# Copying the softmax denominators one place later on ScalarE in windowed attention

## The chip, the cores and the metric

The kernel runs on one core of a Trainium2 chip. The metric is the device time of one execution in microseconds, the median of several runs. Engines are named as in the profile: PE (TensorE matmul; PEld its weight loads), DVE (VectorE), ACT (ScalarE), POOL (GpSimd), SP (SyncE, which issues the weight loads here). Each engine works its own list of instructions in order; they meet only through semaphores.

## The reference

Two layers over 1024 latent tokens and 256 context tokens, model width 1024, all in float32. A layer normalizes and modulates its tokens, projects them once into the inputs of four branches (windowed attention, short convolution, bidirectional retention, 2-D Fourier), gates and projects each branch, merges them, and adds the result to the stream. The change touches only the attention branch: 8 heads of width 64 with 2 key/value heads, query blocks of 128 tokens, each block looking at itself, its two neighbours and all context tokens, with a learned sink logit in the softmax:

```
s_loc = einsum("bnqkgd,bnjkd->bnkgqj", qb, kb) * scale      # 3 blocks of 128 keys, band mask
s_ctx = einsum("bnqkgd,bjkd->bnkgqj", qb, kc) * scale       # 256 context keys
p = softmax(concatenate([s_loc, s_ctx, sink_l], axis=-1))
o = einsum(p[local], vb) + einsum(p[context], vc)
...
total += gates[i] * ((ys[i] * silu(zs[i])) @ w_os[i])        # i = 0 is attention
```

The context tokens have their own, unwindowed attention in the first layer.

## The kernel before

The program is written by hand, one list of instructions for each engine, with the order on each engine fixed by the source. Matrix products are done in split float32: each operand is a high part and a low remainder (`_hi`, `_lo`), and products are sums of two or three matmuls. Outside attention PE works through weight units of 128x512 that SP loads, ACT splits into a high part (line 1114) and POOL into a low part (line 556).

Attention is one loop over pairs. A pair is one query block of 128 tokens and two heads; the latent stream of a layer has 8 blocks times 4 head pairs, so 32 pairs, the context stream of the first layer has 8 pairs. The loop runs on four engines at once, each skewed by some iterations. In iteration g:

- PE (line 758 on): scores of the first head of pair g; products of probabilities and values for pair g-3 (chunks 0 and 1); scores of the second head of pair g; values chunk 2 of pair g-3; `turn_over(g-2)` (line 793, transposes the reciprocal denominators of pair g-2 into bank 6 of PSUM, columns 256 to 383); then `turn(g-1, 2)`, `turn(g-1, 0)`, `turn(g-1, 1)` (line 803), which transpose the probabilities of pair g-1 into PSUM in three chunks, up to 8 at a time of 128x128. Chunk 2 lies in bank 6 too, columns 0 to 255.
- DVE (line 1817 on): `low(g-2, 2)`, `maximum(2g)` (row maximum of the first head's scores), `low(g-2, 0)`, `one_over(g-1)` (reciprocal), `low(g-2, 1)`, `maximum(2g+1)`, and in even iterations `add_halves`. `low` (line 1840) subtracts the high part of a chunk from PSUM to get the low part.
- ACT (line 1259 on): `exps(2g)` (exponentials of the first head and their sum), in even iterations `low_half`, `save(g-1, 2)` (the high part of chunk 2), `save_over(g-2)` (line 1291, copies the turned reciprocals from bank 6 to SBUF), `exps(2g+1)`, `save(g-1, 0)`, `save(g-1, 1)`.
- POOL (line 578 on): `widen(g)` spreads the reciprocals, and in even iterations `gated` multiplies reciprocals, attention output and gate of two pairs.

The first and the last block of the latent stream have one neighbour only: 4 blocks of keys instead of 5, so their chunk 2 is empty and no `save`, `low` or `turn` of chunk 2 is issued for them. Blocks 1 to 6 have one (a 128x256 piece). The context stream has chunk 0 alone.

Four waits tie the copied reciprocals to the rest. `save_over` waits for `over_turned` (and from the fifth pair on for `weighed` of POOL). PE's `turn_over(g-2)` waits until the reciprocals of pair g-3 are saved. POOL's `gated` waits for two saved pairs. And DVE's `low(g, 2)` has this:

```
if c == 2 and g:
    eng.wait_ge(sem["over_saved"], saved + g)
```

so that the subtraction of chunk 2 of pair g starts only when the reciprocals of pair g-1 have been saved; it stands at the head of DVE's iteration.

Of the kernel before, what the change touches and what calls it, by code (L numbers as in the profile page):

```python
# [154 lines left out]
def trunk(nc, a, out):  # L155

    with ExitStack() as ctx:
# [241 lines left out]
        def chunk(p, qb, c):  # L399

            return max(min(key_blocks(p, qb) - 2 * c, 2), 0)

        def heads_of(g):

            return slice(2 * (g % 2), 2 * (g % 2) + 2)

        def turned_chunk(c, blocks):

            return ps[:, 4 + c, 0:blocks * 2 * P].rearrange("p (j h n) -> p j h n", h=2, n=P)
# [22 lines left out]
        def attention_steps(p):  # L432

            return [(qb, 2 * pair + hh) for pair in range(HEADS // 2) for qb in range(p.NT) for hh in range(2)]
# [667 lines left out]
        def _(eng):  # L1102
# [10 lines left out]
            def act(dst, src, func=ACT.Copy, **kw):  # L1113
                return eng.activation(dst, src, func, **kw)  # L1114
# [144 lines left out]
            def attention(p):  # L1259
                steps = attention_steps(p)  # L1260

                def width(qb):
                    return 0 if p.ctx else (3 - (qb == 0) - (qb == p.NT - 1)) * P

                def sink_column(n):

                    h = steps[n][1]
                    act(ps[:, 2 * (n % 2) + 1, CTX:CTX + 1], sink[:, h:h + 1]).then_inc(
                        sem["sink_col"], tally.up("sink_col"))

                def exps(n):
                    qb, h = steps[n]
                    L, c, k = width(qb), 2 * (n % 2), n % 4
                    eng.wait_ge(sem["max"], tally.take("max"))
                    s_view = ps[:, c:c + 2, :].rearrange("p a n -> p (a n)")[:, 512 - L:513 + CTX]
                    eng.activation(prob[:, n % 4, 0:L + CTX + 1], s_view, ACT.Exp, bias=soft[:, k, 0:1], scale=1.0,  # L1276
                                   accum_out=soft[:, k, 1:2]).then_inc(sem["prob"], tally.up("prob"))
                    if n + 2 < len(steps) and (n + 2) // 2 % p.NT == 0:
                        eng.wait_ge(sem["prob"], tally.now("prob"))
                        sink_column(n + 2)  # L1280

                weighed = tally.now("weighed")

                def save(g, c):
                    blocks = chunk(p, steps[2 * g][0], c)
                    if blocks:
                        eng.wait_ge(sem[f"pT_turned{c}"], tally.take(f"pT_turned{c}"))
                        eng.activation(pT_hi[:, 2 * c:2 * c + blocks, heads_of(g), :], turned_chunk(c, blocks), ACT.Copy).then_inc(  # L1288
                            sem[f"pT_high{c}"], tally.up(f"pT_high{c}"))

                def save_over(g):

                    eng.wait_ge(sem["over_turned"], tally.take("over_turned"))
                    if g > 3:
                        eng.wait_ge(sem["weighed"], weighed + g // 2 - 1)
                    act(over[p.s][:, g % 4, :], ps[:, 6, 2 * P:3 * P]).then_inc(sem["over_saved"], tally.up("over_saved"))

                def low_half():

                    eng.wait_ge(sem["pv"], tally.take("pv"))  # L1300
                    if tally.now("out_sum"):
                        eng.wait_ge(sem["out_sum"], tally.now("out_sum"))
                    tally.skip("out_sum", 1)
                    eng.activation(o_low[:, :, :].rearrange("p h n -> p (h n)"), ps[HD:P, 7, :],
                                   ACT.Copy).then_inc(sem["out_low"], tally.up("out_low"))

                eng.activation(kc[:, :, 0, :], kd_c[:, :, :], ACT.Copy).then_inc(sem["act_own"], tally.up("act_own"))
                eng.activation(vc[:, :, :, 0, :], v_c[:, :, :].rearrange("p t (k d) -> p t k d", k=2),
                               ACT.Copy).then_inc(sem["a_split_high"], tally.up("a_split_high"))  # L1310
                sink_column(0)
                sink_column(1)
                pairs = len(steps) // 2
                for g in range(pairs + 3):
                    if g < pairs:
                        exps(2 * g)
                    if g > 2 and g % 2 == 0:
                        low_half()
                    if 0 < g <= pairs:
                        save(g - 1, 2)  # L1320
                    if 1 < g <= pairs + 1:
                        save_over(g - 2)
                    if g < pairs:
                        exps(2 * g + 1)
                    if 0 < g <= pairs:
                        save(g - 1, 0)
                        save(g - 1, 1)
                tally.skip("weighed", pairs // 2)

# [178 lines left out]
            for p in passes:  # L1508
# [25 lines left out]
                tile_range(p, A_Z, B_U)  # L1534
                stage_end(eng, tally, "act")
                attention(p)
                stage_end(eng, tally, "act")
                eng.dma_start(r_tab[:, :, :], a["ret"]).then_inc(sem["ret_in"], tally.up("ret_in", 16))
# [667 lines left out]
```

## Time and profile before

| what | value |
|---|---|
| median of 3 runs | 2722.34 us (2715.86 to 2727.31) |
| the profiled execution, its own time | 2722.34 us |
| its span, first to last instruction | 2720.4 us |
| mean granted TensorE clock | 0.973 |
| busy share of the span: PE, PEld, DVE, ACT, POOL | 94%, 78%, 41%, 41%, 46% |
| context attention, first layer | about 97 to 122 us |
| latent attention, first layer | about 548 to 671 us |
| latent attention, second layer | about 1732 to 1858 us |

The span is the time between the first and last instruction; 1.94 us of the execution lie around it. The share of an engine is an average over stages that are bound by different things, so the attention windows have to be read by themselves. In a timeline, a row is the start of an instruction, its duration, the engine and line, and what it writes and reads; in square brackets stands how long the engine had been idle before it and which engine ended that. An instruction can start before the one ahead of it on its engine has written its last result, so the distance from start to start is a little shorter than the duration shown.

### The profile page before, as it was taken

Reading aid. Unit: us, or ns where it says so; the run is one execution under the profiler, and the core shown is the slowest. Engines: PE = TensorE matmul, PEld = TensorE weight load, DVE = VectorE, ACT = ScalarE, POOL = GpSimd, SP = SyncE. Lnnn points to the kernel's source line nnn. Section 1 sums busy time; section 2 is a strip of 40 time slices with the busy share of each in tenths; the row PEclk is TensorE's granted clock in tenths of the full one; section 3 lists DMA queues with packets and bytes.
Section 4 is the critical chain, followed back from the end, with each engine's and each line's share of the span. In section 5 each row is a group of like instructions: output and inputs, shape, how many; then the busy total and the mean of one; then the engine's idle time right before and its main releaser. Section 6 shows DMA issues by size and latency. Waiting matters only on the chain.

```text
span 2720.4 us, 40081 instructions
## 1 busy us (share of the span) xinstructions
PE 2549.5 (94%) x13081; PEld 2133.3 (78%) x13081; DVE 1121.1 (41%) x1660; ACT 1128.5 (41%) x2341; POOL 1240.3 (46%) x1016
## 2 busy tenths in 40 slices
PE   7888977999999989999999989999999899999997
PEld 2787966799888767777888867898888688888886
DVE  2443336387254323223343366482434233333332
ACT  2734554287221454434433343594214433343332
POOL 1556972223222268865655442122213455555553
PEclk9888998999999999999999989999999999999999
DMA  5345661100121045544433431001211333344333
GB/s 232 98 118 163 189 199 60 47 1 10 50 62 34 29 141 160 158 132 132 144 112 107 146 112 43 20 1 36 63 38 34 97 112 108 111 132 147 111 109 120
DMA packets 392337, 266.46 MB, mean 98 GB/s; under 512 B 16262, under 2 KB 361494, under 8 KB 390682
## 3 DMA queue, kind: packets, MB, share of 16 engines
q1 hardware_dynamic: 379552, 231.26, 28.7%
q10 hardware_dynamic: 12668, 33.67, 3.5%
q8 instruction: 70, 1.15, 0.2%
q14 instruction: 47, 0.39, 0.0%
HBM read 255.42 MB, written 9.45 MB: 97 GB/s over the span
## 4 chain that ended last, share of the span: by engine, by line
PE 76%; issue 9%; POOL 7%; DVE 5%; ACT 2%; DMA 1%; POOLq 0%; ACTq 0%; DVEq 0%; SPq 0%
PE ps L655 73%; POOL w_lo L556 7%; PE ps L814 2%; DVE softmax_stats L1828 1%; DVE norm_tmp L1723 0%; DVE x_post L2129 0%; DVE a_probT_lo L1578 0%; DVE hT_lo L1578 0%; PE ps L687 0%; DMA w_ada<-in_w_ada 0%; DVE r_prev L1928 0%; PE ps L754 0%; DVE a_out_sum L1578 0%; PE ps L800 0%; DVE x_post L1682 0%
## 5 line engine op out<-in xcount | busy, mean ns | idle before, releaser
L556 POOL TENSOR_TENSOR w_lo<-w_raw,w_hi 128x512 fp32r<-128x512 f32 x834 | 1126.3, 1361 | 1110.1 <-ACT w_hi L1114 1101.4
L655 PE MATMUL ps<-hT_hi,w_hi 128*128 128x512 f32 (+1 forms) x2528 | 952.6, 377 | 53.0 <-POOL w_lo L556 29.1
L1114 ACT ACTIVATE w_hi<-w_raw 128x512 fp32r<-128x512 f32 x834 | 518.9, 629 | 1031.8 <-PE ps L655 867.0
L655 PE MATMUL ps<-hT_lo,w_hi 128*128 128x512 f32 (+1 forms) x2528 | 937.7, 371 | 0.0
L655 PE MATMUL ps<-hT_hi,w_lo 128*128 128x512 f32 (+1 forms) x2528 | 937.5, 371 | 0.0
L655 PEld LDWEIGHTS ps<-hT_hi,w_hi 128*128 128x128 f32 x2528 | 486.7, 193 | 150.1 <-POOL w_lo L556 31.3
L655 PEld LDWEIGHTS ps<-hT_hi,w_lo 128*128 128x128 f32 x2528 | 486.5, 192 | 79.8
L655 PEld LDWEIGHTS ps<-hT_lo,w_hi 128*128 128x128 f32 x2528 | 487.3, 193 | 75.9
L1578 DVE TENSOR_TENSOR merge_tmp<-merge_tmp,ps 128x512 f32<-128x512 f32 (+1 forms) x160 | 101.6, 635 | 698.9 <-PE ps L655 426.3
L1578 DVE TENSOR_TENSOR merge_tmp<-merge_tmp 128x512 f32<-128x512 f32 (+1 forms) x120 | 165.0, 1375 | 4.1
L655 PE MATMUL ps<-yT_hi,w_hi 128*128 128x512 f32 (+1 forms) x400 | 147.6, 369 | 2.5 <-DVE yT_lo L1578 2.4
L655 PE MATMUL ps<-yT_lo,w_hi 128*128 128x512 f32 (+1 forms) x400 | 147.1, 368 | 0.0
L655 PE MATMUL ps<-yT_hi,w_lo 128*128 128x512 f32 (+1 forms) x400 | 147.0, 368 | 0.0
L1828 DVE TENSOR_REDUCE softmax_stats<-ps 128x1 f32<-128x641 f32 (+2 forms) x144 | 107.2, 745 | 35.2 <-PE ps L655 34.3
L655 PE MATMUL ps<-w_hi,total_hi 128*128 128x512 f32 x288 | 112.6, 391 | 3.0 <-POOL w_lo L556 2.3
L1276 ACT ACTIVATE a_prob<-ps,softmax_stats 128x641 f32<-128x641 f32 (+2 forms) x144 | 106.6, 740 | 20.5 <-DVE softmax_stats L1828 18.7
L1578 DVE TENSOR_TENSOR a_probT_lo<-ps,a_probT_hi 128x512 fp32r<-128x512 f32 (+1 forms) x184 | 111.6, 611 | 6.2 <-ACT a_probT_hi L1288 3.4
L655 PE MATMUL ps<-w_hi,total_lo 128*128 128x512 f32 x288 | 112.1, 389 | 0.0
L655 PE MATMUL ps<-w_lo,total_hi 128*128 128x512 f32 x288 | 112.1, 389 | 0.0
L587 POOL COPY a_one_over<-softmax_stats 128x128 f32<-128x128 f32 x64 | 18.7, 292 | 198.0 <-DVE softmax_stats L1838 198.0
L1288 ACT ACTIVATE a_probT_hi<-ps 128x512 fp32r<-128x512 f32 (+1 forms) x184 | 92.4, 541 | 10.4 <-PE ps L814 9.3
L814 PE MATMUL ps<-ident,a_prob 128*128 128x128 f32 x640 | 86.3, 279 | 4.6 <-DVE a_probT_lo L1578 4.4
(252 smaller groups left out, 2859.2 us busy)
## 6 DMA issues: line engine op xcount, KB each, us to landing
w_raw<-in_w_in SPq DMA_DIRECT2D x512, 256.0 KB, 2.9
w_raw<-in_w_o_rest SPq DMA_DIRECT2D x120, 256.0 KB, 2.9
w_raw<-in_w_out SPq DMA_DIRECT2D x80, 256.0 KB, 2.8
w_ada<-in_w_ada SPq DMA_DIRECT2D x8, 1536.0 KB, 9.3
w_raw<-in_w_ada SPq DMA_DIRECT2D x48, 256.0 KB, 2.8
w_raw<-in_w_o_attn SPq DMA_DIRECT2D x40, 256.0 KB, 2.9
w_raw<-in_dft_x SPq DMA_DIRECT2D x32, 256.0 KB, 2.8
gate_row<-gate_rows ACTq DMA_DIRECT2D x5, 512.0 KB, 3.6
```

The source lines that it names most:

```text
L556: eng.tensor_tensor(w_lo[:, r, :], raw[:, r, :], w_hi[:, r, :].bitcast(F32), ALU.subtract).then_inc(sem["w_split"], tally.up("w_split"))
L587: eng.tensor_copy(over_cols[p.s][:, g % 2, :].rearrange("p (h d) -> p h d", d=HD), soft[:, heads_of(g), 2:3].to_broadcast([P, 2, HD])).the ...
L655: return eng.matmul(dst, lhsT, rhs, start=start, stop=stop)
L814: last = eng.transpose(dst[:, j, hh, :], prob[:, 2 * (g % 2) + hh, w], ident[:, :])
L1114: return eng.activation(dst, src, func, **kw)
L1276: eng.activation(prob[:, n % 4, 0:L + CTX + 1], s_view, ACT.Exp, bias=soft[:, k, 0:1], scale=1.0, accum_out=soft[:, k, 1:2]).then_inc(sem[ ...
L1288: eng.activation(pT_hi[:, 2 * c:2 * c + blocks, heads_of(g), :], turned_chunk(c, blocks), ACT.Copy).then_inc(sem[f"pT_high{c}"], tally.up( ...
L1578: return eng.tensor_tensor(dst, x, y, op)
L1828: eng.tensor_reduce(soft[:, n % 4, 0:1], view, AX.X, ALU.max, negate=True).then_inc(sem["max"], tally.up("max"))
```

## The change

In ACT's list for attention, `save_over(g-2)` moves from behind `save(g-1, 2)`, ahead of `exps(2g+1)`, to behind `save(g-1, 0)`, ahead of `save(g-1, 1)`. No instruction, wait or DMA is added or removed, and no other engine's list changes.

```diff
                     if 0 < g <= pairs:
                         save(g - 1, 2)
-                    if 1 < g <= pairs + 1:
-                        save_over(g - 2)
                     if g < pairs:
                         exps(2 * g + 1)
                     if 0 < g <= pairs:
                         save(g - 1, 0)
+                    if 1 < g <= pairs + 1:
+                        save_over(g - 2)
+                    if 0 < g <= pairs:
                         save(g - 1, 1)
```

ACT's list in the latent attention of the first layer before the change, for a pair whose chunk 2 is not empty. Here `a_prob` is what `exps` writes, `a_probT_hi` is `save` (128x256 is chunk 2, 128x2x256 are chunks 0 and 1), `a_one_over_rows` is `save_over`:

```order
L1304 ACTIVATE a_out_low<-ps 64x512 [waits out_sum,pv]
L1288 ACTIVATE a_probT_hi<-ps 128x256 [waits pT_turned2]
L1114 ACTIVATE a_one_over_rows<-ps 128x128 [waits weighed,over_turned]
L1276 ACTIVATE a_prob,softmax_stats<-ps,softmax_stats 128x641 [waits max]
L1288 ACTIVATE a_probT_hi<-ps 128x2x256 [waits pT_turned0]
L1288 ACTIVATE a_probT_hi<-ps 128x2x256 [waits pT_turned1]
```

The same stretch of ACT's list after the change:

```order
L1304 ACTIVATE a_out_low<-ps 64x512 [waits out_sum,pv]
L1288 ACTIVATE a_probT_hi<-ps 128x256 [waits pT_turned2]
L1276 ACTIVATE a_prob,softmax_stats<-ps,softmax_stats 128x641 [waits max]
L1288 ACTIVATE a_probT_hi<-ps 128x2x256 [waits pT_turned0]
L1114 ACTIVATE a_one_over_rows<-ps 128x128 [waits weighed,over_turned]
L1288 ACTIVATE a_probT_hi<-ps 128x2x256 [waits pT_turned1]
```

The copy of the reciprocals now stands behind the second head's exponentials and behind the copy of chunk 0.

DVE's list, the same before and after, at the head of an iteration. `a_probT_lo` is `low`, `TENSOR_REDUCE` is `maximum`, `RECIPROCAL` is `one_over`; the first row is `low` of chunk 2 with its wait for the saved reciprocals:

```order
L1578 TENSOR_TENSOR a_probT_lo<-ps,a_probT_hi 128x256 [waits over_saved,pT_high2]
L1828 TENSOR_REDUCE softmax_stats<-ps 128x1 [waits score]
L1578 TENSOR_TENSOR a_probT_lo<-ps,a_probT_hi 128x2x256 [waits pT_high0]
L1838 RECIPROCAL softmax_stats<-softmax_stats 128x2 [waits over_wide,prob]
L1578 TENSOR_TENSOR a_probT_lo<-ps,a_probT_hi 128x2x256 [waits pT_high1]
L1828 TENSOR_REDUCE softmax_stats<-ps 128x1 [waits score]
```

Nothing moved here; both maxima for which ACT's exponentials wait stand behind the row that waits for the copied reciprocals.

## Rows read from the trace of the kernel before

**Rows 1.** The page, part 1: busy time of each engine over the span.

```profile
PE 2549.5 (94%) x13081; PEld 2133.3 (78%) x13081; DVE 1121.1 (41%) x1660; ACT 1128.5 (41%) x2341; POOL 1240.3 (46%) x1016
```

**Rows 2.** Windows over the three attention stretches: length, busy by engine, PEclk, DMA.

```profile
97.00:122.00 25.00, 18.76 (x103) 15.58 (x104) 15.49 (x40) 19.06 (x61) 7.12 (x15) 0.79 0.07 20
550.00:671.00 121.00, 119.70 (x946) 115.58 (x945) 106.82 (x212) 106.69 (x265) 31.30 (x63) 0.99 0.01 1
1732.00:1858.00 126.00, 123.73 (x958) 119.44 (x957) 108.17 (x214) 108.69 (x270) 31.44 (x63) 0.97 0.01 1
```

**Rows 3.** Chain that ended last, first layer's latent attention: start, length, work.

```profile
588.81 1.14 PE ps L814 x10
...
618.86 1.13 PE ps L814 x10
```

**Rows 4.** Timeline of DVE, one full iteration and the next one's first instruction.

```profile
594.31 0.42 DVE L1578 TENSOR_TENSOR a_probT_lo<-ps,a_probT_hi 128x256 fp32r<-128x256 f32 x1
594.65 0.81 DVE L1828 TENSOR_REDUCE softmax_stats<-ps 128x1 f32<-128x641 f32 x1
595.39 0.68 DVE L1578 TENSOR_TENSOR a_probT_lo<-ps,a_probT_hi 128x512 fp32r<-128x512 f32 x1
595.98 0.16 DVE L1838 RECIPROCAL softmax_stats<-softmax_stats 128x2 f32<-128x2 f32 x1
596.06 0.67 DVE L1578 TENSOR_TENSOR a_probT_lo<-ps,a_probT_hi 128x512 fp32r<-128x512 f32 x1
596.65 0.81 DVE L1828 TENSOR_REDUCE softmax_stats<-ps 128x1 f32<-128x641 f32 x1
597.51 0.42 DVE L1578 TENSOR_TENSOR a_probT_lo<-ps,a_probT_hi 128x256 fp32r<-128x256 f32 x1
```

**Rows 5.** Timeline of ACT, the same iteration and the start of the next.

```profile
597.14 0.27 ACT L1114 ACTIVATE a_one_over_rows<-ps 128x128 f32<-128x128 f32 x1
597.50 0.80 ACT L1276 ACTIVATE a_prob<-ps,softmax_stats 128x641 f32<-128x641 f32 x1
...
598.28 1.07 ACT L1288 ACTIVATE a_probT_hi<-ps 128x512 fp32r<-128x512 f32 x2
...
599.30 0.80 ACT L1276 ACTIVATE a_prob<-ps,softmax_stats 128x641 f32<-128x641 f32 x1
...
600.32 0.59 ACT L1304 ACTIVATE a_out_low<-ps 64x512 f32<-64x512 f32 x1
```

**Rows 6.** Timeline of ACT: the copy that DVE's row of 605.12 waited for.

```profile
604.75 0.27 ACT L1114 ACTIVATE a_one_over_rows<-ps 128x128 f32<-128x128 f32 x1
```

**Rows 7.** Timeline of DVE: first and last `low` of chunk 2 in three head pairs.

```profile
556.16 0.41 DVE L1578 TENSOR_TENSOR a_probT_lo<-ps,a_probT_hi 128x256 fp32r<-128x256 f32 x1
575.08 0.42 DVE L1578 TENSOR_TENSOR a_probT_lo<-ps,a_probT_hi 128x256 fp32r<-128x256 f32 x1 [0.20 <-ACT a_one_over_rows L1114]
586.76 0.42 DVE L1578 TENSOR_TENSOR a_probT_lo<-ps,a_probT_hi 128x256 fp32r<-128x256 f32 x1
605.12 0.42 DVE L1578 TENSOR_TENSOR a_probT_lo<-ps,a_probT_hi 128x256 fp32r<-128x256 f32 x1 [0.19 <-ACT a_one_over_rows L1114]
616.80 0.42 DVE L1578 TENSOR_TENSOR a_probT_lo<-ps,a_probT_hi 128x256 fp32r<-128x256 f32 x1
```

**Rows 8.** Timeline of ACT at the first `low` of chunk 2.

```profile
557.06 1.07 ACT L1288 ACTIVATE a_probT_hi<-ps 128x512 fp32r<-128x512 f32 x2
```

**Rows 9.** Timeline of DVE at the end of the loop.

```profile
665.19 0.42 DVE L1578 TENSOR_TENSOR a_probT_lo<-ps,a_probT_hi 128x256 fp32r<-128x256 f32 x1 [0.19 <-ACT a_one_over_rows L1114]
666.33 0.69 DVE L1578 TENSOR_TENSOR a_probT_lo<-ps,a_probT_hi 128x512 fp32r<-128x512 f32 x1 [0.72 <-ACT a_probT_hi L1288]
```

**Rows 10.** Windows elsewhere: PE busy and the granted clock, columns as before.

```profile
152.00:156.00 4.00, 2.08 (x18) 1.87 (x16) 3.20 (x7) 0.62 (x2) 0.00 (x0) 1.00 0.36 102
156.00:160.00 4.00, 2.59 (x12) 2.59 (x13) 3.00 (x3) 1.84 (x5) 3.91 (x4) 0.51 0.23 66
176.00:188.00 12.00, 9.58 (x80) 8.75 (x78) 5.46 (x13) 4.70 (x11) 8.04 (x7) 1.00 0.36 103
```

## The prediction

> **What bounds the kernel now.** I read the busy shares first [rows 1]: PE is at work for 94% of the span and every other engine for under half of it, so the whole kernel is PE's. That mean says nothing about the stage that the change touches, so next come the windows [rows 2]. In the first layer's latent attention PE is busy for 119.70 of 121 us, but DVE (106.82) and ACT (106.69) are busy for 88% too: this stage is nearly balanced between three engines, unlike the rest. The chain of waits says who sets the pace: it runs along PE from one block of transposes to the next, and the same place in the pattern comes back from 588.81 to 618.86 [rows 3], 30.05 us for 8 pairs, 3.76 us a pair. What waits there are lies within it; windows and chain leave PE only 1.3 us idle in the first layer and 2.3 us in the second [rows 2]. The last view is the timeline of DVE and ACT, since a chain shows who was late and not how near the next one was.
>
> In the timeline one DVE iteration starts with `low` of chunk 2 and its six instructions stand one behind the other [rows 4]. From start to start: 0.34 (`low` 2), 0.74 (`maximum`), 0.59 (`low` 0), 0.08 (`one_over`), 0.59 (`low` 1); the second `maximum` lasts 0.81. The next `low` 2 starts at 597.51. ACT's copy of the reciprocals ran from 597.14 to 597.41 [rows 5]. It is ready 0.10 us before DVE starts, just what the signal takes: at 604.75 + 0.27 = 605.02 the copy ended, and the row that waited for it by name started at 605.12 [rows 6, 7]. So DVE's wait for the copy has no slack in this iteration, and bites already where the profile names it.
>
> **The change, part by part.** Nothing is added or removed: 64 copies in the two latent attentions and 8 in the context one keep their 0.27 us. PE's, DVE's, POOL's and SP's lists are the same, and no DMA is moved. What moves is the moment at which a copy is done, and who waits for it.
>
> *The gain.* `exps(2g+1)` no longer has the copy in front. It can start earlier by at most the copy's 0.27 us, and only where it doesn't wait for DVE's second `maximum`. At 597.50 it does wait: that maximum ended at 596.65 + 0.81 = 597.46 [rows 4, 5]. Where it doesn't, PE is still the one that sets the end, so all that could come back is PE's idle time, 3.6 us over both layers. The lower bound of this part is 0, the upper -3.6 us. I take 0.
>
> *The loss.* The copy now stands behind `exps(2g+1)` and `save(g-1, 0)`, and the first thing in DVE's next iteration waits for it. Queued behind that waiting `low` 2 are both maxima of the iteration, and ACT's exponentials wait for the maxima. That closes a ring through one iteration:
>
> - DVE, from the start of `low` 2 to the end of the second `maximum`: 0.34 + 0.74 + 0.59 + 0.08 + 0.59 + 0.81 = 3.15 us [rows 4];
> - the signal from DVE to ACT: 597.46 to 597.50, 0.04 [rows 4, 5];
> - ACT, `exps(2g+1)` to the start of `save(g-1, 0)`: 598.28 - 597.50 = 0.78 [rows 5];
> - `save(g-1, 0)` to the next start: the two saves together take 1.07 and one of them 0.59 (a single row of a half copy, the `low_half` of as many columns at 600.32), so 0.48 [rows 5];
> - the copy, 0.27, and the signal back to DVE, 0.10 [rows 6, 7].
>
> Together 4.82 us. Before, the copy lay ahead of `exps(2g+1)`, so DVE's next iteration didn't wait for the exponentials of this one, and PE's 3.76 us decided. The ring doesn't care how early a pair began; each pass costs 4.82 us. ACT's other work fits beside it: from the start of `low` 2, `exps(2g)` can begin after 0.34 + 0.81 + 0.04 = 1.19, then come about 1.0 for it (599.30 to 600.32 [rows 5], the largest such distance that I see), 0.6 for `low_half` and 0.3 for `save` of chunk 2, which ends at 3.1, just under the 3.19 at which `exps(2g+1)` becomes due. PE's 3.76 us fits too, with 1.06 us of idle time a pair.
>
> *How many passes.* Blocks 1 to 6 of the 8 in a head pair have a chunk 2. So there are 6 such `low` in a group of 8 pairs and 5 full passes between them: 5 x 4.82 = 24.1 us (the last of them has narrower scores and is a little shorter; I leave that). Before, first to last took 605.12 - 586.76 = 18.36 us, and in the first group 575.08 - 556.16 = 18.92 [rows 7]. The way from the last of one group to the first of the next, over the two edge blocks, took 616.80 - 605.12 = 11.68 [rows 7]. There the ring is open, because DVE has no `low` 2 to issue, and PE and ACT set the pace again; I keep 11.68, with 0.3 to either side.
>
> *Sum for one layer.* The first `low` 2 started at 556.16. It must now wait for a copy behind the save that started at 557.06 [rows 8]: 557.06 + 0.48 + 0.27 + 0.10 = 557.91, +1.75. First group: 24.1 - 18.92 = +5.18. Three more groups: 3 x (24.1 - 18.36) = +17.22. At the end of the loop, 1.14 us passed between the last `low` 2 and `low` 0, 0.72 of them idle behind a save that will by then be done [rows 9]; that distance falls to 0.34, -0.80. Together +23.35. The second layer has the same 32 pairs at the same spacing, so +46.7 for both.
>
> *Context attention.* It has no chunk 2, so no `low` waits and the ring isn't there. PE's `turn_over` waits for the copy of the pair before, which comes later but still ahead of the next iteration's transposes. PE is busy for 18.76 of 25 us there [rows 2], a wait could be short and not hidden. Bounds: 8 copies earlier out of the way of the exponentials, -2.2 us, and 8 waits as long as the copy, +2.2. I take 0.
>
> *What rests on it.* The profiled execution took 2722.34 us (its span 2720.4 and 1.94 around it), which is also the median. 2722.3 + 46.7 = 2769.0 us.
>
> *The clock.* PE will be busy for about 3.76 of 4.82 us, 78%, in most of 250 us. In the trace before, 9.58 busy of 12 us (80%) went at a granted clock of 1.00, while 2.08 of 4 us (52%) was followed by 0.51, the 1.2 GHz level [rows 10]. By the nearest row the clock stays at 2.4 GHz, and I add nothing. The Trainium skill (TensorE: Matmul & The Clock Gate, Part 1) says that the array runs throttled by default and that activity releases it. By that rule a stage that had PE saturated and now leaves it waiting in each pair is one where the slow level can appear; the trace agrees as far as the 52% row goes, and the 80% row speaks against it here.
>
> **The rivals.**
>
> *The clock falls as well.* For it: the new idle time, and 0.79 in the context attention, which has PE busy for 75% [rows 2]. Against: the 80% row. At 1.2 GHz PE needs up to 2 x 3.76 = 7.5 us a pair and is the bound again. If it is low for a fifth of the two stages, some 55 of 280 us, each of those us yields 4.5/7.5 of the work (4.5 being about the mean of 4.82 and the quicker edge pairs), so 55 x 0.4 = 22 us more: 2791; at a tenth, 2780.
>
> *The delay is paid once in a group, not in each pair.* DVE's `low` 2 would start late by 597.50 + 0.78 + 0.48 + 0.27 + 0.10 - 597.51 = 1.6 us and the engines then run skewed by that much at the old pace. This needs slack in the ring that I can't find, since `maximum` stands behind the wait and ahead of the exponentials. 8 groups x 1.6 = 13: 2735.
>
> *Not slower.* PE hides it all: if the copy still comes before DVE is ready, or DVE finds `low` 2 free, the stage stays PE's 3.76 us a pair, and the earlier exponentials give back some of PE's 3.6 us. Place: the head of DVE's iteration. It decides if the copy ends 0.10 us ahead of DVE's turn, and in [rows 4, 5] it has no slack at all to give while it moves back by 0.78 + 0.48 us. 2719 to 2722.
>
> *The change doesn't do what it says.* ACT's list shows the copy moved in all three attentions; I give this nothing.
>
> **How the numbers follow.** Forecast 0.73, its own range 2760 to 2778 (0.3 at each of six crossings, 0.1 at each of 40 passes, context 2 either way, first and last pass). Clock 0.13, once a group 0.09, not slower 0.05. The range 2752 to 2787 holds the forecast, the lighter half of the clock case, and a sum with a third of the passes partly covered; it leaves out the rest. About 0.5% (13.6 us, so 2736) is what a measurement of this kernel tells from no change. Once a group falls within it: half of its chance and most of the 0.05 give same 0.09; slower 0.90; faster 0.01, for PE's idle time in the stages is 0.13% of the whole.
>
> **What would show each step.** In the changed kernel's profile: DVE's idle time ahead of `low` of chunk 2, put down to ACT's copy of the reciprocals, grows from single rows of 0.2 us to about 1 us in each of 46 or so rows. Two `low` 2 inside a group stand 4.8 us apart, and the last of one group and the first of the next stay near 11.7. Both latent windows grow by about 23 us with DVE's and ACT's busy time unchanged, and nothing outside them moves. The clock there reads 0.97 or more. The prediction is wrong if the spacing stays under 4.3 us, if the wait shows on ACT or PE instead of DVE, or if time moves in the projection, retention or merge stages.

## Result and profile after

The changed kernel takes 2765.49 us (median of 4 runs, 2764.65 to 2768.68) against 2719.1 us before (median of 4 in the same comparison, 2714.12 to 2727.31). The ratio is 1.017 with a 95% interval of 1.0141 to 1.0199: 46.4 us slower. The forecast was 2769.0, its own range 2760 to 2778. One execution of experiment 6, of 7053.43 us, was disturbed for a reason that is not known, and the ratio there leaves it out.

The page of the changed kernel, parts 1 and 4 and three groups of part 5:

```profile
PE 2563.7 (93%) x13081; PEld 2125.6 (77%) x13081; DVE 1119.7 (41%) x1660; ACT 1128.9 (41%) x2341; POOL 1239.2 (45%) x1016
...
PE 69%; issue 9%; DVE 9%; POOL 6%; ACT 5%; DMA 1%; POOLq 0%; ACTq 0%; DVEq 0%; SPq 0%
...
L1276 ACT ACTIVATE a_prob<-ps,softmax_stats 128x641 f32<-128x641 f32 (+2 forms) x144 | 106.3, 738 | 78.8 <-DVE softmax_stats L1829 77.0
L1579 DVE TENSOR_TENSOR a_probT_lo<-ps,a_probT_hi 128x512 fp32r<-128x512 f32 (+1 forms) x184 | 111.4, 610 | 66.0 <-ACT a_one_over_rows L1114 64.0
L814 PE MATMUL ps<-ident,a_prob 128*128 128x128 f32 x640 | 102.4, 283 | 28.2 <-DVE a_probT_lo L1579 26.5
```

The same three groups on the page of the kernel before:

```profile
L1276 ACT ACTIVATE a_prob<-ps,softmax_stats 128x641 f32<-128x641 f32 (+2 forms) x144 | 106.6, 740 | 20.5 <-DVE softmax_stats L1828 18.7
L1578 DVE TENSOR_TENSOR a_probT_lo<-ps,a_probT_hi 128x512 fp32r<-128x512 f32 (+1 forms) x184 | 111.6, 611 | 6.2 <-ACT a_probT_hi L1288 3.4
L814 PE MATMUL ps<-ident,a_prob 128*128 128x128 f32 x640 | 86.3, 279 | 4.6 <-DVE a_probT_lo L1578 4.4
```

The shares of part 1 are those of [rows 1] within a point: the engines do the same work. PE's busy time reads 14 us higher for the same list of instructions; the 640 transposes alone read 102.4 us instead of 86.3. Probably a matmul whose successor has to wait shows more of its own duration; no run tests that. The change is in part 5, behind the last bar: idle time, and what ended most of it. DVE sat idle ahead of `a_probT_lo` (`low`) for 64.0 us until ACT's copy of the reciprocals was done, in all 48 rows of chunk 2; before, ACT's saves ended most of its 6.2 us. ACT sat idle ahead of its exponentials for 77.0 us until DVE's maxima were done (18.7 before), and PE ahead of its transposes for 26.5 us until DVE's `low` was done (4.4 before). The three add up to far more than the 46 us lost, because they are stations of one ring and overlap.

The same windows as in [rows 2], of the changed kernel:

```profile
97.00:122.00 25.00, 19.38 (x102) 15.66 (x103) 15.62 (x40) 18.54 (x60) 6.74 (x15) 0.79 0.06 19
550.00:671.00 121.00, 107.73 (x799) 96.39 (x797) 90.20 (x181) 91.17 (x227) 24.97 (x51) 1.00 0.00 1
1732.00:1858.00 126.00, 110.20 (x760) 97.68 (x759) 80.47 (x160) 86.70 (x210) 23.84 (x46) 0.97 0.02 5
```

In the second and third row all engines got less done in the same time, and PEclk hasn't fallen. The third row must be read with care: the second layer's stage now begins some 16 us later, at 1744.50. From the first copy of the context keys (line 1308) to the last `low_half` (line 1304) the stages take:

| stage | before | after | difference |
|---|---|---|---|
| context attention | 26.32 | 26.72 | +0.40 |
| latent attention, first layer | 127.86 | 151.86 | +24.00 |
| latent attention, second layer | 129.00 | 151.66 | +22.66 |

The two latent stages give 46.7 us. The span of the profiled execution grew by only 40.7 us (2761.1 against 2720.4): what lies outside the three stages was 6.4 us shorter in this one execution (40.7 - 0.4 - 46.7), with a granted clock of 0.96 against 0.90 from 123 to 300 us. Over the profiles of all eight kernels that clock reads between 0.89 and 0.96, and 0.96 also with the copy taken off ACT (experiment 6), so I don't put it down to the change. The medians, 46.4 apart, agree with the stages.

A group is the 8 pairs of one head pair, one after the other. DVE's timeline of the changed kernel, the first two `low` of chunk 2, then the last of the same group and the first of the next group; these answer to [rows 7]:

```profile
553.99 0.43 DVE L1579 TENSOR_TENSOR a_probT_lo<-ps,a_probT_hi 128x256 fp32r<-128x256 f32 x1 [1.68 <-ACT a_one_over_rows L1114]
558.81 0.42 DVE L1579 TENSOR_TENSOR a_probT_lo<-ps,a_probT_hi 128x256 fp32r<-128x256 f32 x1 [1.68 <-ACT a_one_over_rows L1114]
...
577.95 0.42 DVE L1579 TENSOR_TENSOR a_probT_lo<-ps,a_probT_hi 128x256 fp32r<-128x256 f32 x1 [1.80 <-ACT a_one_over_rows L1114]
590.03 0.42 DVE L1579 TENSOR_TENSOR a_probT_lo<-ps,a_probT_hi 128x256 fp32r<-128x256 f32 x1 [0.90 <-ACT a_one_over_rows L1114]
```

Two neighbours stand 4.82 us apart, to the hundredth the sum of the ring. The wait in brackets is 1.68 in one iteration and 0.90 in the next, because `add_halves` (0.78 from start to start) fills part of it in the even ones. The spacing doesn't care: it is 4.82 in both.

The chain that ended last in the changed kernel, one pass of the ring (start, length, work). Before, this chain ran along PE [rows 3]:

```profile
626.42 0.81 DVE softmax_stats L1829
627.23 0.60 DVE a_probT_lo L1579
627.83 0.07 DVE softmax_stats L1839
627.90 0.59 DVE a_probT_lo L1579
628.49 0.74 DVE softmax_stats L1829
629.23 0.02 issue
629.25 0.03 ACT a_prob L1276
629.28 0.67 issue
629.95 0.19 ACT a_prob L1276
630.14 0.49 ACT a_probT_hi L1288
630.63 0.17 ACT a_one_over_rows L1114
```

It shows the ring station by station: maximum, `low` 0, reciprocal, `low` 1, maximum, then on ACT the exponentials (the 0.67 of issue lies within them), the save of chunk 0 and the copy, and back to `low` 2 at 630.89. PE isn't in it.

### The profile page after: what moved, and what is told of

It is laid out like the page before. It is cut to its first block, busy times and chain, and to the rows that moved or that the text cites. A ratio compares the mean times of both kernels' runs of the same rounds, so it can differ in the third digit from the quotient of the medians.

```text
span 2761.1 us, 40081 instructions
## 1 busy us (share of the span) xinstructions
PE 2563.7 (93%) x13081; PEld 2125.6 (77%) x13081; DVE 1119.7 (41%) x1660; ACT 1128.9 (41%) x2341; POOL 1239.2 (45%) x1016
## 4 chain that ended last, share of the span: by engine, by line
PE 69%; issue 9%; DVE 9%; POOL 6%; ACT 5%; DMA 1%; POOLq 0%; ACTq 0%; DVEq 0%; SPq 0%
PE ps L655 68%; POOL w_lo L556 6%; DVE a_probT_lo L1579 3%; DVE softmax_stats L1829 3%; ACT a_probT_hi L1288 1%; ACT a_prob L1276 1%; PE ps L814 0%; DVE x_post L2130 0%; DVE norm_tmp L1724 0%; PE ps L687 0%; DVE hT_lo L1579 0%; ACT a_one_over_rows L1114 0%; DMA w_ada<-in_w_ada 0%; DVE r_prev L1929 0%; PE ps L754 0%
## 5 line engine op out<-in xcount | busy, mean ns | idle before, releaser
L814 PE MATMUL ps<-ident,a_prob 128*128 128x128 f32 x640 | 102.4, 283 | 28.2 <-DVE a_probT_lo L1579 26.5
L587 POOL COPY a_one_over<-softmax_stats 128x128 f32<-128x128 f32 x64 | 18.7, 292 | 244.7 <-DVE softmax_stats L1839 244.7
L814 PEld LDWEIGHTS ps<-ident,a_prob 128*128 128x128 f32 x640 | 71.9, 144 | 50.3 <-issue 47.9
```

What stands on the lines that cost most here:

```text
L587: eng.tensor_copy(over_cols[p.s][:, g % 2, :].rearrange("p (h d) -> p h d", d=HD), soft[:, heads_of(g), 2:3].to_broadcast([P, 2, HD])).the ...
L814: last = eng.transpose(dst[:, j, hh, :], prob[:, 2 * (g % 2) + hh, w], ident[:, :])
```

## Experiments

Six kernels were run, each against the kernel before, which was timed anew for experiments 1 to 4 (2721.34 us) and for 5 and 6 (2717.84 us). Experiments 1 and 2 put the copy in other places on ScalarE, 3 and 5 keep the changed place and move DVE's waiting subtraction, 4 makes the change in the context attention alone, and 6 takes the copy off ScalarE. The diffs of 1, 2, 3 and 5 are against the changed kernel, those of 4 and 6 against the kernel before.

**1. The copy one place earlier: behind `exps(2g+1)`, ahead of both saves.**

```diff
                     if g < pairs:
                         exps(2 * g + 1)
+                    if 1 < g <= pairs + 1:
+                        save_over(g - 2)
                     if 0 < g <= pairs:
                         save(g - 1, 0)
-                    if 1 < g <= pairs + 1:
-                        save_over(g - 2)
-                    if 0 < g <= pairs:
                         save(g - 1, 1)
```

> ScalarE's copy of the reciprocals stands behind exps(2g+1) but ahead of both saves, in all attentions. Ring theory (each pass of the ring through one iteration is paid): the ring is shorter by one save, 4.82 - 0.48 = 4.34 us between two chunk 2 subtractions of a group; 40 passes x 0.48 = 19 us and two shorter entries of 0.5 less than the changed kernel, about 2745. Rival (the delay is paid once in a group): 8 x 0.48 = 4 us less, about 2761. Rival (PE hides what is left): back to about 2719.

Measured: 2747.85 us against 2721.34, ratio 1.0096 (1.0067 to 1.0126). The latent stages take 140.32 and 141.18 us, 24.6 us over those before and 22.0 less than the changed kernel. DVE's timeline, two neighbours inside a group:

```profile
559.90 0.42 DVE L1578 TENSOR_TENSOR a_probT_lo<-ps,a_probT_hi 128x256 fp32r<-128x256 f32 x1 [1.19 <-ACT a_one_over_rows L1114]
564.24 0.42 DVE L1578 TENSOR_TENSOR a_probT_lo<-ps,a_probT_hi 128x256 fp32r<-128x256 f32 x1 [0.42 <-ACT a_one_over_rows L1114]
```

4.34 us apart, as the ring without the save has it. The median is 3 us above the 2745 expected. Paid once in a group it would have been 2761; hidden by PE, 2719.

**2. The copy one place later: at the end of ACT's iteration.**

```diff
                     if 0 < g <= pairs:
                         save(g - 1, 0)
+                        save(g - 1, 1)
                     if 1 < g <= pairs + 1:
                         save_over(g - 2)
-                    if 0 < g <= pairs:
-                        save(g - 1, 1)
```

> The copy stands behind both saves, at the end of ScalarE's iteration, in all attentions. Ring theory: the ring is longer by one save, 4.82 + 0.48 = 5.30 us between two chunk 2 subtractions of a group; 40 x 0.48 + 1 = 20 us more than the changed kernel, about 2785. Rival (paid once in a group): 8 x 0.48 = 4 us more, about 2769. The clock may show below 0.97 in the attention windows if 30% idle time on PE is too much; then more than 2785.

Measured: 2791.2 us against 2721.34, ratio 1.0264 (1.0236 to 1.0292). The stages take 163.59 and 163.51 us, 23.6 more than the changed kernel. DVE's timeline and the window over the first layer's stage:

```profile
562.52 0.42 DVE L1578 TENSOR_TENSOR a_probT_lo<-ps,a_probT_hi 128x256 fp32r<-128x256 f32 x1 [2.16 <-ACT a_one_over_rows L1114]
567.83 0.42 DVE L1578 TENSOR_TENSOR a_probT_lo<-ps,a_probT_hi 128x256 fp32r<-128x256 f32 x1 [1.39 <-ACT a_one_over_rows L1114]
```

```profile
545.00:705.00 160.00, 135.24 (x956) 118.49 (x956) 107.50 (x214) 108.91 (x269) 30.92 (x63) 0.98 0.00 1
```

5.31 us apart, 5.30 expected; the median is 6 us above the 2785 expected. The granted clock reads 0.98 although PE is idle for a sixth of the window by its own record, so the clock has no part here either. Experiments 1 and 2 and the changed kernel lie on one line: each save put into the ring costs 0.48 us a pass and 22 to 24 us in all. That is about 3 to 4 us more than 40 passes give, because the way over the edge blocks grew by a save too: between the last `low` 2 of a group and the next group's first it is 11.59 us in experiment 1 (577.11 to 588.70), 12.08 in the changed kernel and 12.56 in experiment 2 (583.62 to 596.18). So did the way from the stage's first instruction to the first `low` 2.

**3. Less queued behind the wait: DVE's `low` 2 behind the first maximum.** The changed order on ACT stays.

```diff
-                    if 1 < g <= pairs + 1:
-                        low(g - 2, 2)
                     if g < pairs:
                         maximum(2 * g)
                     if 1 < g <= pairs + 1:
+                        low(g - 2, 2)
                         low(g - 2, 0)
```

> The changed kernel, and on DVE low(g-2, 2) with its wait moves behind maximum(2g). The copy itself is as late as in the changed kernel. Ring theory: the first maximum (0.74 us) is no longer inside the ring, 4.82 - 0.74 = 4.08 us between two chunk 2 subtractions; 40 x 0.74 = 30 us less than the changed kernel, about 2736. Rival (what costs is the lateness of the copy, for PE's turn_over or POOL, and not what is queued behind DVE's wait): no change, about 2765 or a little more, since the subtraction itself is not earlier.

Measured: 2741.41 us against 2721.34, ratio 1.0076 (1.0053 to 1.0099); stages 136.39 and 136.86. ACT's copies and DVE's timeline:

```profile
572.30 0.28 ACT L1114 ACTIVATE a_one_over_rows<-ps 128x128 f32<-128x128 f32 x1
...
576.40 0.28 ACT L1114 ACTIVATE a_one_over_rows<-ps 128x128 f32<-128x128 f32 x1
```

```profile
572.68 1.02 DVE L1579 TENSOR_TENSOR a_probT_lo<-ps,a_probT_hi 128x256 fp32r<-128x256 f32 x2
...
576.77 1.02 DVE L1579 TENSOR_TENSOR a_probT_lo<-ps,a_probT_hi 128x256 fp32r<-128x256 f32 x2
```

The first of each `x2` is `low` 2. It starts 0.10 us after the copy's end both times (572.58, 576.68) and the spacing is 4.09, 4.08 expected. No idle time is shown in brackets, because DVE was busy with the maximum until just then: the maximum that ends at 572.64 stands in parallel to the copy now, no longer behind it. In these rows both end within 0.1 us of each other, and the ring without the maximum only just decides: from the maximum's start to that of `low` 2 it is 0.87 and 0.84 us (571.81 to 572.68, 575.93 to 576.77) where [rows 4] have 0.74. The stages are 30.3 us shorter than the changed kernel's, as the ring has it (30). The medians are only 24.1 us apart, and this one is 5 us above the 2736 expected. 2.2 of the 5 stand in the kernel before too (2721.34 against 2719.1); for the rest the four executions, 2736.3 to 2748.68, spread too far to say. What costs is not that the copy is late, but which instructions stand between the wait and the exponentials.

**4. The changed order in the context attention alone.**

```diff
-                    if 1 < g <= pairs + 1:
+                    if 1 < g <= pairs + 1 and not p.ctx:
                         save_over(g - 2)
                     if g < pairs:
                         exps(2 * g + 1)
                     if 0 < g <= pairs:
                         save(g - 1, 0)
+                    if 1 < g <= pairs + 1 and p.ctx:
+                        save_over(g - 2)
+                    if 0 < g <= pairs:
                         save(g - 1, 1)
```

> The changed order in the 8 pairs of the context attention alone, the latent attentions as in the kernel before. Theory: nothing in the context attention waits longer than before, 2719 plus or minus 2 (within what can be measured). Rival: the move costs something on all 72 pairs alike, 8/72 of 46 us, 5 us more; the context attention's length in the trace, before 26.3 us from the first key copy to the last low_half, then reads 31.

Measured: 2718.45 us against 2721.34, ratio 0.9998 (0.9985 to 1.0012). The context attention took 26.84 us in this profile, 26.32 before. Nothing that can be measured; the 31 us of the rival is out. All of the change's loss that can be measured is in the latent stages.

**5. The ring made shorter than PE's pace: `low` 2 behind the maximum and behind `low` 0.** The changed order on ACT stays.

```diff
-                    if 1 < g <= pairs + 1:
-                        low(g - 2, 2)
                     if g < pairs:
                         maximum(2 * g)
                     if 1 < g <= pairs + 1:
                         low(g - 2, 0)
+                        low(g - 2, 2)
```

> The changed kernel, and on DVE low(g-2, 2) with its wait moves behind maximum(2g) and behind low(g-2, 0). The copy is as late as in the changed kernel. Ring theory: the ring is 4.09 (as measured with the subtraction second) less low 0's 0.60 = 3.49 us, under the 3.76 us of PE, so PE sets the pace again and nearly all of the loss is gone though the changed order on ScalarE stays: 2719 plus the 0.4 us at each crossing and a later entry, 2722, between 2717 and 2728. Rival (lateness costs in proportion, whatever the pace of PE): 40 x 0.6 = 24 us less than with the subtraction second, and no floor. Rival (PE's turn_over, which needs this subtraction, now waits for it instead): 2735 or more, with PE's wait for DVE ahead of turn_over in the trace.

Measured: 2729.53 us against 2717.84, ratio 1.0046 (1.0028 to 1.0063). The stages take 133.04 and 132.79 us, 37.7 less than the changed kernel, but 9.0 more than before. The 2722 expected was missed by 7 us, just outside the 2717 to 2728 given with it. The chain that ended last shows why:

```profile
590.35 0.06 issue
590.41 0.30 PE ps L800
590.71 1.11 PE ps L814 x10
591.82 2.82 PE ps L655 x20
594.64 0.12 PE ps L800
594.77 1.11 PE ps L814 x10
```

In this stretch it runs along PE again, so the ring through the copy no longer decides. But the first turn of the reciprocals (L800, `turn_over`) stands with 0.06 + 0.30 us in it, where it took 0.11 before the change. For that instruction PE's idle times are these; the kernel before has none ahead of it:

```profile
L800 PE MATMUL ps<-ident,a_one_over x64: 270/298/304, 550.2 to 1856.2; 128*128 128x128 f32 x64
...
  issue: 9.7, 29
  DVE a_probT_lo L1579: 2.5, 4
```

`turn_over` waits for the subtraction of chunk 2, which now comes third on DVE. DVE's timeline there, the second row being `low` 0 and `low` 2:

```profile
592.57 0.83 DVE L1829 TENSOR_REDUCE softmax_stats<-ps 128x1 f32<-128x641 f32 x1
593.31 1.01 DVE L1579 TENSOR_TENSOR a_probT_lo<-ps,a_probT_hi 128x512 fp32r<-128x512 f32 x2
```

From one `turn_over` to the next, 590.41 to 594.48 in PE's timeline, it is 4.07 us, where before the change four such steps took 3.85 on average (588.54 to 603.95). That is a second ring, shorter than the first one was: `turn_over`, transposes and scores on PE (2.16 us to the maximum's start), maximum and `low` 0 and subtraction on DVE (1.75, to 594.32), and 0.16 to the next `turn_over`. Over a whole group it gives 31.23 us (586.36 to 617.59) instead of the 30.05 before, 1.18 more, and 8 groups of that are 9.4 us, about the 9.0 measured. The prediction of 2722 missed it: it took the ring through the copy for the only one. The rival that named `turn_over` had the place right and the price too high (2735 or more). The second ring is read from these rows; no run tests it by itself.

**6. The copy taken off ScalarE: DVE copies the reciprocals itself, right behind `low` 2.** This is made from the kernel before; ACT's `save_over` and DVE's wait for it go. The three pieces shown are DVE's loop, DVE's `low` and ACT's loop; the function itself, with its waits for `over_turned` and `weighed`, moves to DVE as well.

```diff
                     if 1 < g <= pairs + 1:
                         low(g - 2, 2)
+                    if g > 2:
+                        save_over(g - 3)
                     if g < pairs:
                         maximum(2 * g)
...
-                        if c == 2 and g:
-                            eng.wait_ge(sem["over_saved"], saved + g)
...
-                    if 1 < g <= pairs + 1:
-                        save_over(g - 2)
                     if g < pairs:
                         exps(2 * g + 1)
```

> The kernel before, but DVE itself copies the reciprocals, right behind low 2, one iteration later than ScalarE did; ScalarE has no copy and DVE no wait for one. Ring theory: no ring is left, ScalarE is 0.27 us a pair freer, and PE's 3.76 us decides as before: 2719 plus or minus 5. Rival (DVE becomes the bound): DVE's iteration is 3.07 + 0.25 from start to start and 0.88 for add_halves in every second one, 3.76 on average and 4.2 in an even one, so up to 0.2 us a pair, 2732.

Measured: 2724.28 us against 2717.84, ratio 1.0022 (1.0011 to 1.0033). Its stages take 129.00 and 128.86 us, 1.0 us over those before together. No ring shows where DVE's subtraction waits for no copy, and DVE did not become the bound; but freeing ACT of 0.27 us a pair brought nothing, since PE set the pace. Of the 6 us by which the median is slower only 1 stands in the stages that were changed; where the rest lies I leave open.

One variant is not among these runs: the changed order with DVE's wait simply dropped. `low` 2 on DVE and the copy on ACT both read bank 6 of PSUM, and the wait is what keeps them apart. The Trainium skill (PSUM — Partial Sum Buffer, PSUM bank collisions raise a hardware error) says that two engines must not access one bank in the same partitions at once, reads against reads included; no run here shows it. Experiments 3, 5 and 6 break the ring in ways that keep them apart.

## Why the prediction was right, and where its terms missed

**The bound before.** Nearly balanced engines with PE ahead, and a wait for the copy without slack: the change put 1.26 us of work ahead of the copy and the wait became the bound. Experiment 5 confirms PE's role from the other side: with the ring short enough, the chain is PE's again. One reading was too simple: between the rows shown in [rows 3] the chain leaves PE once in 8 pairs, at the edge blocks, for DVE's maxima, `low` and `add_halves` (613.18 to 616.78), so PE alone does not set the pace there.

**The gain, 0.** ACT's exponentials no longer had the copy in front, but they waited for DVE's maxima, 77.0 us over the run.

**The ring, 4.82 us.** Measured 4.82. Two of its terms are confirmed apart: the save is worth 0.48 to 0.49 (experiments 1 and 2), the first maximum 0.73 (experiment 3, 4.82 - 4.09).

**Five passes in a group, 24.1 us.** Measured 23.96 (553.99 to 577.95 in the changed kernel), as the narrower scores of the edge block, which the prediction left out, make the last pass 4.68.

**The way over the edge blocks, 11.68 with 0.3 either way.** This step was mis-sized: 12.08 (577.95 to 590.03). The old value was kept on the ground that the ring is open there. But the first `low` 2 of the next group waits for the moved copy too. The prediction charged that wait once in a layer, at the entry (+1.75), and not at the three later groups. ACT's timeline ahead of the third group's first `low` 2, which stands at 616.80 before and at 626.08 after; before:

```profile
615.85 0.27 ACT L1114 ACTIVATE a_one_over_rows<-ps 128x128 f32<-128x128 f32 x1
616.03 0.80 ACT L1276 ACTIVATE a_prob<-ps,softmax_stats 128x641 f32<-128x641 f32 x1
```

and after:

```profile
624.43 0.80 ACT L1276 ACTIVATE a_prob<-ps,softmax_stats 128x641 f32<-128x641 f32 x1
625.22 0.59 ACT L1288 ACTIVATE a_probT_hi<-ps 128x512 fp32r<-128x512 f32 x1
625.70 0.28 ACT L1114 ACTIVATE a_one_over_rows<-ps 128x128 f32<-128x128 f32 x1
```

From the exponentials to `low` 2 it was 0.77 us (616.03 to 616.80) and is 1.65 (624.43 to 626.08, which is 0.10 after the copy's end), 0.88 more. From the group's last `low` 2 to these exponentials it was 10.91 (605.12 to 616.03) and is 10.44 (613.99 to 624.43), 0.47 less. Together that is 0.41 at this crossing. Experiments 1 and 2 agree: each save put ahead of the copy lengthens the crossing by one save. Six crossings cost 0.4 us each, 2.4 us in all; the narrower last passes give some 1.6 of it back over both layers.

**Entry and end of the loop, +1.75 and -0.80.** Measured from the stage's first instruction, the first `low` 2 stood at 12.98 us before (556.16 - 543.18) and at 14.89 after (553.99 - 539.10): +1.91. In the second layer it was 14.04 (1742.59 - 1728.55) and is 14.73 (1759.23 - 1744.50): only +0.69, so this term was 1.1 us too large there. From the last `low` 2 to the last `low_half` it was 5.85 us in the first layer and is 5.06: -0.79.

**The sum, +46.7.** The stages differ by 46.7 and the medians by 46.4. That the sum meets them to the tenth is luck, since the misses above cancel: 2.4 us of crossings against 1.6 of narrower passes and 1.1 of the second layer's entry. The forecast's 2769 is above the 2765.5 measured because it starts at 2722.3, the time of one execution, while the median of the kernel before in the comparison was 2719.1.

**Context attention, 0.** +0.4 us in the profile, nothing in experiment 4.

**The clock.** The rival of a falling clock is out. These windows of the changed kernel hold nearly the whole of both stages:

```profile
545.00:690.00 145.00, 129.16 (x943) 115.58 (x943) 106.09 (x212) 107.30 (x266) 30.70 (x62) 0.99 0.00 1
1750.00:1895.00 145.00, 129.37 (x943) 115.70 (x943) 106.08 (x213) 107.81 (x266) 30.73 (x62) 0.99 0.00 1
```

**The other rivals.** Paid once in a group (2735) falls by the spacing of each pass; not slower falls by the result.

## What to carry to other kernels

When an instruction is moved behind others on its engine, follow the one that waits for it: look at what is queued behind that wait on the other engine, and whether any of it feeds the instructions that the moved one now stands behind. If so there is a ring, and its length from start to start, signals included, is a floor for every pass, no matter how much slack the busy shares show. A ring costs only what it has over the pace of the bounding engine, so it can be mended either by moving the signal earlier or by taking work out from behind the wait; here the place before the change was already the best of those tried in the latent attention. And when one ring is broken, look for the next: the instruction that was moved out of the way has readers of its own (experiment 5).

## What the runs showed of the hardware

Signals between engines were steady to a hundredth of a microsecond: 0.09 to 0.10 us from the end of ACT's copy to the start of DVE's subtraction in the rows used (572.58 to 572.68 in experiment 3, 605.02 to 605.12 before), and 0.04 us from DVE to ACT (597.46 to 597.50 before). With them, a ring worked out from one execution of the kernel before came out within 0.01 us in all four places (4.82, 4.34, 4.09 and 5.31 measured, against 4.82, 4.34, 4.08 and 5.30). What I had not expected is that a lengthening of only 1.18 us in a group of 8 pairs, in experiment 5, could be followed row by row to one instruction, and is still worth 9 us.
